# A hybrid encoder layer: the backward scan's end and the output projection in one stage, SiLU in the column stage, sums spread as float32r rows

## The chip, the core and the metric

One core of a Trainium2 chip runs the whole layer as one program. The metric is the device time of one execution in microseconds, the median of three timed runs. TensorE (PE) does the matmuls and, on its own track, the weight loads (PEld); VectorE (DVE), ScalarE (ACT) and GpSimd (POOL) do the elementwise work; the DMA queue used here belongs to SyncE (SP).

## What is computed

The reference is an encoder layer on 2304 rows of width 1024, in float32: 256 rows of a prompt and 2048 of a sample, which are 2 and 16 tiles of 128 rows. One input projection feeds attention heads (512 columns) and a Mamba-2 mixer (512 columns). The outputs of the two stand side by side, go through an output projection, a gated residual and a norm, then through a mixture of experts. What matters here is the mixer and the projection:

```python
xbc = jax.nn.silu(conv(xbc) + conv_b)            # 5 taps along the sequence, 768 channels
xs, Bm, Cm = split(xbc)                          # 8 heads of 64; 2 groups of 64 states
dt  = softplus(dt_raw + dt_bias); A = -exp(a_log)
y_f = ssd_scan(xs, dt[:, :, 0], A[0], Bm, Cm)    # chunks of 128 rows
y_b = flip(ssd_scan(flip(xs), flip(dt[:, :, 1]), A[1], flip(Bm), flip(Cm)))
y   = (y_f + y_b + d_skip * xs) * silu(z)
y   = grouped rmsnorm(y) * norm_g
out = x + gate1 * (concat(attn, y) @ w_out)      # then rmsnorm, shift, scale, router, experts
```

Inside a scan each chunk needs the prefix sums of dt·A along its rows, the exponentials of the differences of these sums between every two rows (the decays), the product of the decays with C·Bᵀ, that product with x·dt, and a state of 64 x 64 a head that is carried from chunk to chunk.

## The kernel before

The program is a row of stages, each a block with its own semaphores; between two of them all engines meet at a barrier. In a block each engine has its own list of instructions in the order in which it was written, and waits on semaphores; nothing reorders them. The order of the calls in each engine's function is therefore the schedule.

**Rows and columns.** The first stage normalises the rows and projects q, k, v, z and dt; z goes to DRAM as it is (`R["z"]`). `columns_phase` projects the 768 channels x, B and C with the channels on the partitions: 5 runs of tiles (2, then four times 4) by 6 blocks of 128 channels, 30 places of up to 24 float32r matmuls. ACT copies each result from PSUM (L714), DVE does the five taps, SP waits for `conv_ready` and stores the result to `R["conv"]` in 3 slots (L683). SP also loads the next run, and slices of w_ada.

**Scan.** After the attention stages `ssm_phase` has x, B and C (2304 columns each) in SBUF. At its start ACT applies SiLU to them (L1211), DVE and PE make the prefix sums of all chunks with three matmuls (L1271 to L1273). Then a loop over 18 chunks runs, the first two and last two written out, the rest in pairs. For each chunk POOL spreads the sums over a diagonal (`diag_sums`, L1168, once for each direction: 8 heads x 128 columns), separates C by group (`split_c`) and scales x (`scale_x`, four instructions). PE turns x, B, C by transposes (`turn`), makes each row's sums visible on all partitions by a product of ones with the diagonals (`spread`, L1291, four float32 passes of 512 columns for the two directions), from which it subtracts by an identity in float32r (L1294), and computes `states`, `carried` (L1308) and `inside` (L1313). ACT copies (L1224, L1225, L1232) and makes the eight exponentials a direction (L1241). DVE makes the chunk's statistics (`stage`, L1379), multiplies the decays by C·Bᵀ (`weights`, L1386), carries the state and adds up y (`add_up`, L1405 to L1408). SP issues nothing in this stage. The states of the backward scan are made here too (L1248), not yet carried; y of all 18 chunks stays in SBUF. PE's order in a chunk is

```python
turn(c + 1, 1 - p)
spread(c + 1, 0)
states(c, p)
carried(c, p)
inside(c, p, 0)
spread(c + 1, 1)
inside(c, p, 1)
```

**Backward sweep.** `back_phase` goes over the chunks from last to first. SP loads z in three parts (L1466) and then w_out (4 MB) into the place of x and B; ACT applies SiLU to z; PE does two matmuls a chunk (L1487); DVE carries the state (L1501, L1506), scales (L1515), adds to y (L1522) and gates with z (L1528). SP stores the gated rows (256 KB a tile) to the right half of `R["mix"]`, in 4 slots.

**Output projection.** `output_phase` goes over the tiles from first to last. SP loads mix rows (`load_mix`, L1607), residual rows, and the constants and router weights (L1626). For a tile: ACT sums squares (`mix_rms`, L1650, then a square root), DVE normalises (`norm_mix`, L1762 and L1764), PE transposes (`turn_mix`, L1694), ACT rounds the transposed tile to float32r (L1668) and DVE takes the rest of it (`rest_mT`, L1769), PE projects with 48 float32r matmuls (rounded by rounded, rounded by rest, rest by rounded; L1724 to L1726; the first tile in float32), DVE makes the gated residual (L1774, L1777), ACT its squares (`h_rms`), DVE the second norm (L1783 to L1785), PE transposes it (`turn_n2`, L1701), ACT copies it, PE multiplies by the router (`route`, L1735). w_out is split once at the stage's start: ACT rounds it in 8 parts, DVE takes the rest (L1804). For tile t SP issues, in this order, the residual rows of t+1, the mix rows of t+2 (which wait until tile t+1 is transposed), the store of h and the store of n2 of t. The next stage begins with SP's load at L1891.

Of the kernel before, what the change touches and what calls it, by code (L numbers as in the profile page):

```python
# [16 lines left out]
P = 128  # L17
# [591 lines left out]
def columns_phase(nc, I, S, R):  # L609
# [6 lines left out]
    OUT = 3  # L616
# [4 lines left out]
    with ctx:  # L621
# [10 lines left out]
        out = sb("conv_out", [P, OUT, CT + 2])  # L632
        wada = sb("w_ada_middle", [P, ADA, MOD_SIDE, MOD_PART])
# [6 lines left out]
        xt_in, stored = [sem(f"run_in{j}") for j in range(2)], [sem(f"conv_stored{j}") for j in range(OUT)]  # L640
        cleared, hi_done, lo_done = sem("conv_cleared"), sem("w_xbc_hi"), sem("w_xbc_lo")
# [14 lines left out]
        def _(sp):  # L656
# [19 lines left out]
            for m in range(len(RUNS)):  # L676
                if m >= 1 and m + 1 < len(RUNS):
                    load_run(m + 1)
                for c in range(XC):
                    n = place(m, c)  # L680
                    sp.wait_ge(conv_ready, n + 1)
# [3 lines left out]
                    if 0 <= i < ADA_SLOTS - ADA:  # L685
                        sp.wait_ge(ada_used, i + 1)
                        load_ada(i + ADA)
            for j in range(NG3 * MOD_SIDE):
                sp.wait_ge(mod_done, j + 1)
                sp.dma_start(R["mod"][:, mod_cols(MOD_FIRST, j)], mrow[side_rows(j), j // MOD_SIDE, :]).then_inc(mod_out, 16)  # L690
            for j in range(OUT):
                sp.wait_ge(stored[j], 16 * len(RUNS) * XC // OUT)
            sp.wait_ge(mod_out, 16 * NG3 * MOD_SIDE)
# [9 lines left out]
        def _(act):  # L703
# [4 lines left out]
            act.wait_ge(cleared, 1)  # L708
            for m in range(len(RUNS)):
                for c in range(XC):  # L710
# [3 lines left out]
                    act.activation(raw[:, c, 4 + CT - width(m):4 + CT], ps[:, c, 0:width(m)], ACT.Copy).then_inc(raw_ready, 1)  # L714

# [388 lines left out]
def ssm_phase(nc, I, S, R):  # L1104
# [6 lines left out]
    ACS, EA, DT, DTDE, CD, NACS = range(6)  # L1111
    with ctx:
# [3 lines left out]
        def sem(name):  # L1116
# [9 lines left out]
        sacs = sb("diag_sums", [P, N2, P])  # L1126
# [15 lines left out]
        loaded, smalls, silu_done = S["ssm_in"], S["ssm_smalls"], sem("silu_done")  # L1142
        prep_a, prep_d, sums_ready, stats_ready, cleared = sem("prep_act"), sem("prep_dve"), sem("sums_ready"), sem("stats_ready"), sem("cleared")
        xs_ready, sacs_ready, sm_ready, turned, xt_ready, cbd_ready = (sem(n) for n in ("xs_ready", "sacs_ready", "sm_ready", "turned", "xt_ready", "cbd_ready"))
        bc_ready, e_ready, g_ready, xd_ready, barred_ready = (sem(n) for n in ("bc_ready", "e_ready", "g_ready", "xd_ready", "barred_ready"))
        st_ready, yof_ready, yd_ready, carry_ready, stb_ready, y_ready, dve_own = (
            sem(n) for n in ("st_ready", "yof_ready", "yd_ready", "carry_ready", "stb_ready", "y_ready", "dve_own"))
        block = ctx.enter_context(nc.Block())

        @block.gpsimd  # L1150
        def _(gp):
            gp.memset(carry[:, :, :], 0.0).then_inc(cleared, 1)
            gp.wait_ge(stats_ready, 1)
            gp.wait_ge(silu_done, XC)
# [8 lines left out]

            def diag_sums(c, d):

                wait_alone(gp, bc_ready, c * 2 + d - 1, S["passed"])
                heads = slice(d * H, (d + 1) * H)
                nc.gpsimd.tensor_tensor(sacs[:, heads, :], S["ident"][:, :].rearrange("p (o n) -> p o n", o=1).to_broadcast([P, H, P]),  # L1168
                                        stats[:, bass.ds(c, 1), ACS, heads].rearrange("p o h -> p (o h)").rearrange("p (h o) -> p h o", o=1).to_broadcast([P, H, P]),
                                        ALU.mult).then_inc(sacs_ready, 1)  # L1170
# [13 lines left out]
            diag_sums(0, 0)  # L1184
            diag_sums(0, 1)
            split_c(1, 1)
            diag_sums(1, 0)
            scale_x(0, 0)
            for c, p in query_tiles(gp, NT):
                if not (isinstance(c, int) and c == NT - 1):  # L1190
                    diag_sums(c + 1, 1)
                    scale_x(c + 1, 1 - p)
                    if not (isinstance(c, int) and c == NT - 2):
                        split_c(c + 2, p)
                        diag_sums(c + 2, 0)

        @block.scalar
        def _(act):
# [18 lines left out]
            act.wait_ge(silu_done, XC)  # L1217
# [50 lines left out]
        def _(pe):  # L1268
# [4 lines left out]
            nc.tensor.matmul(b_y[:, 0:NT * N2], masks[:, 2, :], work[:, 0].rearrange("p c h -> p (c h)"), start=True, stop=True).then_inc(sums_ready, 1)  # L1273

# [30 lines left out]
            def carried(c, p):  # L1305
                wait(pe, y_ready, c)
                wait(pe, carry_ready, c)
# [12 lines left out]
            spread(0, 0)  # L1320
            spread(0, 1)
            for c, p in query_tiles(pe, NT):
                more = not (isinstance(c, int) and c == NT - 1)
                if more:
                    turn(c + 1, 1 - p)
                    spread(c + 1, 0)
# [3 lines left out]
                if more:  # L1330
                    spread(c + 1, 1)
# [3 lines left out]
        def _(dve):  # L1335
# [22 lines left out]
            dve.wait_ge(sums_ready, 3)  # L1358
            nc.vector.tensor_copy(stats[:, :, ACS, 0:H], b_x[:, 0:NT * H].rearrange("p (c h) -> p c h", c=NT))
# [10 lines left out]
            last.then_inc(stats_ready, 1)  # L1370
            dve.wait_ge(stats_ready, 1)
# [30 lines left out]
            def add_up(c, p):  # L1402
# [5 lines left out]
                nc.vector.tensor_tensor(y[:, bass.ds(c, 1), :], yt[:, p].rearrange("p (o n) -> p o n", o=1),  # L1408
                                        xd[:, p, 4, :].rearrange("p (o n) -> p o n", o=1), ALU.add).then_inc(y_ready, 1)
# [16 lines left out]
def back_phase(nc, I, S, R):  # L1426

# [7 lines left out]
    SLOTS, PARTS = 4, 3  # L1435
    with ctx:
        def sb(name, shape, dt=F32):
            return ctx.enter_context(nc.sbuf_tensor(name, shape, dt))

# [1218 lines left out]
```

## Time and profile before

The three timed runs took 3249.34 us in the median (3246.58 to 3250.06). The profiled execution took 3244.3, of which the instructions span 3242.1.

| stage | from, us of the span | to |
|---|---|---|
| scan (`ssm_phase`) | 1416 | 1675 |
| backward sweep (`back_phase`) | 1675 | 1734 |
| output projection (`output_phase`) | 1734 | 2076 |

How to read it: the stages ahead are the input projections (to 549, `columns_phase` from 364) and attention; behind them stand router and experts. Over the span PE is busy 86%, DVE 70%, ACT 47%, POOL 18%, with great differences between the stages. The page's chain of waits names only instructions of the last stage (the last norm and the rows that it reads). In a timeline each row is a start in us from the span's start, a duration in us, the engine, the line, the operation with out<-in, partitions x elements, and in brackets a wait ahead of it and what ended it. A row with xN stands for N instructions in a row. PEclk is the granted clock of TensorE as a share of full speed.

### The profile page before, as it was taken

The numbers are of one execution on the slowest core, as the hardware profiler recorded it, in microseconds if no ns is written. First come the engines' busy times: TensorE is split into PE (matmuls) and PEld (weight loads), VectorE is DVE, ScalarE is ACT, GpSimd is POOL, SyncE is SP. The second block draws the span as 40 slices with busy tenths as digits, with TensorE's granted clock in tenths as the row PEclk, the third lists the DMA queues.
The fourth block names the chain that finished last, engine by engine and source line by source line (L and its number), as shares of the span: only waits on it lengthen the run. The fifth ranks groups of instructions, "written<-read, shape, count | busy, mean of one in ns | idle before, by whom it ended". The sixth has DMA issues, their size and how long they took to land. (4 is left out here: it accounts for less than half of the span.)

```text
span 3242.1 us, 41647 instructions
## 1 busy us (share of the span) xinstructions
PE 2787.6 (86%) x13075; PEld 1943.8 (60%) x13075; DVE 2267.2 (70%) x2349; ACT 1536.5 (47%) x1963; POOL 594.9 (18%) x396
## 2 busy tenths in 40 slices
PE   5999897599999999969974999679999999999930
PEld 3888665344444444436642777567787788777820
DVE  3666555377777777747766444578888888888856
ACT  3444201133333333355542232147777777787744
POOL 0000000000000000028940000023333333333335
PEclk8999898599999999989986999779999999999965
DMA  6544473301101101000034333375688875778357
GB/s 229 182 146 147 183 274 88 127 17 33 29 19 32 29 19 32 14 7 1 0 122 140 123 129 125 117 259 211 240 298 302 301 266 206 252 286 303 125 200 300
DMA packets 228055, 479.18 MB, mean 148 GB/s; under 512 B 21153, under 2 KB 79613, under 8 KB 224925
## 3 DMA queue, kind: packets, MB, share of 16 engines
q1 hardware_dynamic: 212581, 430.70, 38.1%
q0 software_dynamic: 15408, 47.73, 3.8%
q8 instruction: 33, 0.54, 0.1%
q14 instruction: 25, 0.20, 0.0%
q10 hardware_dynamic: 8, 0.01, 0.0%
HBM read 381.61 MB, written 105.16 MB: 150 GB/s over the span
## 5 line engine op out<-in xcount | busy, mean ns | idle before, releaser
L2363 DVE TENSOR_TENSOR weights_rest<-w,weights_rounded 128x2048 fp32r<-128x2048 f32 x315 | 715.9, 2286 | 108.8 <-ACT weights_rounded L2296 108.1
L2296 ACT ACTIVATE weights_rounded<-w 128x2048 fp32r x315 | 602.3, 1921 | 144.3 <-PE ps_up L2218 74.5
L1003 ACT ACTIVATE probs<-ps_scores 128x1024 f32<-128x1024 f32 x260 | 266.2, 1024 | 453.2 <-PE ps_scores L942 451.3
L1040 DVE TENSOR_REDUCE part_max<-ps_max 128x2 f32<-128x1024 f32 (+1 forms) x264 | 318.6, 1207 | 192.4 <-PE ps_max L915 192.4
L2218 PE MATMUL ps_up<-weights_rounded,block_T_rounded 128*128 128x512 f32 x832 | 334.9, 403 | 5.2 <-DVE block_T_rest L2371 5.2
L2218 PE MATMUL ps_up<-weights_rounded,block_T_rest 128*128 128x512 f32 x832 | 325.9, 392 | 0.0
L2218 PE MATMUL ps_up<-weights_rest,block_T_rounded 128*128 128x512 f32 x832 | 324.8, 390 | 0.0
L952 PE MATMUL ps_attn<-probs,v 128*64 128x512 f32 x1040 | 283.5, 624 | 0.0
L1057 DVE TENSOR_TENSOR prob_sums<-prob_sums,probs 128x1024 f32<-128x1024 f32 x192 | 233.6, 1217 | 15.5 <-ACT probs L1003 13.9
L941 PE MATMUL ps_scores<-q_rounded_twice,kT 128*128 128x512 f32 x520 | 234.2, 450 | 4.0 <-ACT q_rest_and_max L995 2.8
L942 PE MATMUL ps_scores<-q_rest_and_max,kT 65*128 65x512 f32 x520 | 207.9, 400 | 0.0
L941 PEld LDWEIGHTS ps_scores<-q_rounded_twice,kT 128*128 128x128 f32 x520 | 98.7, 190 | 172.8 <-ACT probs L1003 108.7
L915 PE MATMUL ps_max<-kT,q_for_max 64*128 64x512 f32 (+1 forms) x264 | 136.4, 517 | 65.9 <-DVE part_max L1040 47.3
L494 PE MATMUL ps_proj<-w_rows_rounded,n_rounded 128*128 128x512 f32 (+1 forms) x432 | 159.6, 370 | 25.3 <-DVE w_rows_rest L535 23.8
L2218 PEld LDWEIGHTS ps_up<-weights_rounded,block_T_rounded 128*128 128x128 f32 x832 | 156.9, 189 | 35.5 <-DVE weights_rest L2363 6.4
L2218 PEld LDWEIGHTS ps_up<-weights_rounded,block_T_rest 128*128 128x128 f32 x832 | 156.5, 188 | 34.1
L2218 PEld LDWEIGHTS ps_up<-weights_rest,block_T_rounded 128*128 128x128 f32 x832 | 157.1, 189 | 29.8
L2218 PE MATMUL ps_y<-weights_rounded,expert_hT_rounded 128*128 128x512 f32 x416 | 170.0, 409 | 4.1 <-DVE expert_hT_rest L2379 2.7
L2174 POOL DMA_INDIRECT block_rows<-scratch_n,block_tokens x55 | 105.9, 1925 | 358.0 <-PE ps_blockT L2209 331.9
L2218 PE MATMUL ps_y<-weights_rounded,expert_hT_rest 128*128 128x512 f32 x416 | 162.9, 392 | 0.0
L2218 PE MATMUL ps_y<-weights_rest,expert_hT_rounded 128*128 128x512 f32 x416 | 162.2, 390 | 0.0
L915 PEld LDWEIGHTS ps_max<-kT,q_for_max 64*128 64x128 f32 x264 | 50.7, 192 | 181.2 <-DVE part_max L1040 101.2
(363 smaller groups left out, 5539.7 us busy)
## 6 DMA issues: line engine op xcount, KB each, us to landing
w<-in_w SPq DMA_DIRECT2D x96, 2048.0 KB, 11.5
n_run<-scratch_n SPq DMA_DIRECT2D x18, 1024.0 KB, 9.5
expert_rows<-scratch_y SPq DMA_DIRECT2D x36, 512.0 KB, 8.4
w_ada_middle<-in_w_ada SPq DMA_DIRECT2D x16, 768.0 KB, 6.7
scratch_n<-n_rounded SPq DMA_DIRECT2D x18, 512.0 KB, 2.7
scratch_n<-n_rest SPq DMA_DIRECT2D x18, 512.0 KB, 3.6
scratch_qT<-qT_stage SPq DMA_DIRECT2D x18, 512.0 KB, 3.8
q_rounded_twice<-scratch_qT SPq DMA_DIRECT2D x36, 256.0 KB, 4.3
```

Source lines behind the costliest of these rows:

```text
L494: last = nc.tensor.matmul(ps_o[:, r, 0:width], a[:, p, k, :], w[:, k, c0:c0 + width], start=(k == 0 and a is nh and w is wh), stop=(k == K ...
L915: last = nc.tensor.matmul(ps_m[:, kv, 0:PART], qm[kv * HD:(kv + 1) * HD, p, h, :], keys[:, k0:k0 + PART], start=True, stop=True)
L941: nc.tensor.matmul(out, kT2[:, kv, cols], qh[:, p, heads, :], start=True, stop=False)
L942: last = nc.tensor.matmul(out, kT1[:, kv, cols], ql[:, p, heads, :], start=False, stop=True)
L952: last = nc.tensor.matmul(ps_o[u * HD:(u + 1) * HD, kv, :, :], S["v"][:, first + k + u, kv * HD:(kv + 1) * HD], pf[:, slot(p, n), u * W:(u ...
L1003: act.activation(pf[:, slot(p, n), :], ps_s[:, n % 2, :], ACT.Exp).then_inc(exp_done, 1)
L1040: nc.vector.tensor_reduce(mx[:, p, :, n // H, n % H], ps_m[:, :, 0:PART], AX.X, ALU.max).then_inc(m_taken, 1)
L1057: nc.vector.tensor_tensor(acc[:, :], acc[:, :], pf[:, slot(p, n), :], ALU.add).then_inc(acc_done, 1)
L2174: gp.indirect_dma_start(xg[:, j, :], None, R["n2"], bass.IndirectOffsetOnAxis(ap=idx[:, j, 0:1], axis=0)).then_inc(xg_in[j], 16)
L2218: done = nc.tensor.matmul(out, a, w, start=first and count == 1, stop=last and count == 3 * len(pairs_of))
L2296: act.activation(split_piece(wh, s), raw_piece(s, buf[0]), ACT.Copy).then_inc(hi_done, 1)
L2363: nc.vector.tensor_tensor(split_piece(wl, s), raw_piece(s, buf), split_piece(wh, s).bitcast(F32), ALU.subtract).then_inc(lo_done, 1)
```

## The change

In `columns_phase` ACT applies SiLU to each result of the taps, one place after its copy from PSUM; SP's store waits for that. z goes through SBUF in the same stage: SP loads a tile in each of 18 places, ACT applies SiLU, SP stores it back two places later. The scan's and the sweep's SiLU are gone.

In `ssm_phase` `diag_sums` is gone. At its start DVE copies the sums of all chunks, PE turns them by three transposes, ACT rounds them to float32r, DVE takes the rest, and SP stores both to a table in DRAM (`R["acs"]`): for each chunk four rows of 8 x 128, sums and rests for each direction. For each chunk SP loads its four rows (16 KB) to four partitions of `sum_rows`, whose others are zero, and `spread` multiplies them by a mask of ones on the direction's two partitions, in float32r. SP also loads w_out at the scan's start, into a place of its own, and stores y of each chunk (2 slots) to `R["mix"]`; the last two chunks stay in SBUF.

`back_phase` and `output_phase` become `mix_phase`, which goes over the tiles from the last to the first, k = 0 to 17, written out without a loop. Each engine's list interleaves the sweep of tiles k+2 and k+3 with the projection of tile k. The first tile is projected in float32r like the others. The block that clears released semaphores (`clear_released`) stands behind the scan.

```diff
@@ columns_phase, SP @@
-                    sp.wait_ge(conv_ready, n + 1)
+                    sp.wait_ge(conv_silu, n + 1)
...
+                    j = n - Z_FIRST
+                    if 0 <= j < NT:
+                        wait(sp, z_out[j % ZS], 16 * (j // ZS))
+                        sp.dma_start(zs[:, j % ZS, :], R["z"][j * P:(j + 1) * P, :]).then_inc(z_in[j % ZS], 16)
...
@@ columns_phase, ACT @@
                     act.activation(raw[:, c, 4 + CT - width(m):4 + CT], ps[:, c, 0:width(m)], ACT.Copy).then_inc(raw_ready, 1)
+                    if place(m, c) >= 1:
+                        silu(place(m, c) - 1)
+                    j = place(m, c) - Z_FIRST - 1
+                    if 0 <= j < NT:
+                        act.wait_ge(z_in[j % ZS], 16 * (j // ZS + 1))
+                        act.activation(zs[:, j % ZS, :], zs[:, j % ZS, :], ACT.Silu).then_inc(z_done, 1)
@@ ssm_phase, SP @@
+            sp.dma_start(S["w_out_raw"][:, :, :], I["w_out"].rearrange("l (k p) n -> p (l k) n", p=P)).then_inc(S["w_out_loaded"], 16)
+            for n, done in enumerate((acs_hi, acs_lo)):
+                sp.wait_ge(done, 1)
+                for g in range(GROUPS):
...
+                    sp.dma_start(dst, sums_T[0:CG * N2, n, g, :].bitcast(F32)).then_inc(acs_stored, 16)
+            sp.wait_ge(acs_stored, 16 * 2 * GROUPS)
...
+            for c, p in query_tiles(sp, NT):
+                if not (isinstance(c, int) and c < 2):
+                    wait_alone(sp, bc_ready, c * 2 - 2, S["passed"])
+                sp.dma_start(rows[0:4, p, :].bitcast(F32), R["acs"][bass.ds(c, 1)].rearrange("o d a n -> (o d a) n")).then_inc(rows_in[p], 16)
+                if not (isinstance(c, int) and c < 2):
+                    store_y(c - 2, p)
@@ ssm_phase, POOL @@
             for c, p in query_tiles(gp, NT):
                 if not (isinstance(c, int) and c == NT - 1):
-                    diag_sums(c + 1, 1)
                     scale_x(c + 1, 1 - p)
                     if not (isinstance(c, int) and c == NT - 2):
                         split_c(c + 2, p)
-                        diag_sums(c + 2, 0)
@@ ssm_phase, ACT @@
-            for c in range(XC):
-                act.wait_ge(loaded[c], 32)
-                v = cT[:, :] if c == XC - 1 else xb[:, c, :]
-                act.activation(v, v, ACT.Silu).then_inc(silu_done, 1)
+            act.wait_ge(acs_turned, 1)
+            act.activation(sums_T[0:CG * N2, 0], b_o[0:CG * N2, 0:GROUPS * P].rearrange("p (g n) -> p g n", g=GROUPS), ACT.Copy).then_inc(acs_hi, 1)
@@ ssm_phase, PE @@
-            def spread(c, d):
-                pe.wait_ge(sacs_ready, c * 2 + d + 1)
+            def spread(c, p, d):
+                if d == 0:
+                    pe.wait_ge(rows_in[p], (c - p) * 8 + 16)
...
-                    nc.tensor.matmul(b_a[:, n * 512:(n + 1) * 512], masks[:, 2, :], sacs[:, d * H + n * 4:d * H + n * 4 + 4, :],
+                    nc.tensor.matmul(b_a[:, n * 512:(n + 1) * 512], pick[:, d, :], rows[:, p, n * 512:(n + 1) * 512],
@@ mix_phase: SP @@
+            load_z(0)
+            load_mix(0)
+            load_z(1)
+            load_mix(1)
...
+            load_z(2)
+            load_mix(2)
+            for k in range(NT + 1):
+                if k + 3 < NT:
+                    load_z(k + 3)
+                    load_mix(k + 3)
...
@@ mix_phase: ACT @@
+            for k in range(NT):
+                if k + 1 < NT:
+                    round_mT(k + 1)
+                if k + 2 < NT:
+                    mix_rms(k + 2)
+                if k >= 1:
+                    take_n2T(k - 1)
+                h_rms(k)
@@ mix_phase: PE @@
+            back(1)
+            turn_mix(0)
+            back(2)
+            for k in range(NT):
+                if k + 1 < NT:
+                    turn_mix(k + 1)
+                if k + 3 < NT:
+                    back(k + 3)
+                project(k)
+                if k >= 2:
+                    route(k - 2)
+                if k >= 1:
+                    turn_n2(k - 1)
@@ mix_phase: DVE @@
+            gate_into(0)
+            dve.wait_ge(decay_ready, SSM_G)
+            carry_into(1)
+            dve.wait_ge(gains_in, 32)
+            scale(1)
+            norm_mix(0)
+            add(1)
+            gate_into(1)
+            carry_into(2)
+            scale(2)
+            rest_of_w(range(KC // 2))
+            rest_mT(0)
+            rest_of_w(range(KC // 2, KC))
+            norm_mix(1)
+            for k in range(NT):
+                add(k + 2)
+                gate_into(k + 2)
+                if k + 1 < NT:
+                    rest_mT(k + 1)
+                carry_into(k + 3)
+                scale(k + 3)
...
+                if k + 2 < NT:
+                    norm_mix(k + 2)
+                residual(k, group(k))
+                if k >= 2:
+                    take_logits(k - 2)
+                norm2(k, group(k))
```

## Rows read from the trace of the kernel before

**Rows 1.** Windows: stretch, length, busy us (instructions) per engine, PEclk, DMA share, GB/s.

```profile
...
400.00:490.00 90.00, 90.00 (x410) 61.68 (x411) 52.69 (x87) 7.88 (x14) 0.00 (x0) 1.00 0.76 278
1480.00:1644.00 164.00, 154.94 (x743) 102.19 (x742) 124.16 (x131) 89.25 (x286) 151.51 (x104) 1.00 0.00 0
1674.00:1734.00 60.00, 20.51 (x68) 8.60 (x68) 43.41 (x87) 9.57 (x4) 0.00 (x0) 0.50 0.61 227
...
1779.00:2060.00 281.00, 260.42 (x1315) 222.24 (x1313) 130.17 (x176) 81.99 (x188) 0.00 (x0) 0.93 0.34 121
```

**Rows 2.** Timeline of a scan chunk: start, us, engine, line, operation, [wait].

```profile
...
1512.99 4.73 POOL L1168 TENSOR_TENSOR diag_sums<-ident,stats 128x1024 f32<-128x1024 f32 x2
...
1513.56 2.41 DVE L1386 TENSOR_TENSOR decays<-decays,chunk_rows_CB 128x1024 f32<-128x1024 f32 x1 [2.00 <-ACT decays L1241]
...
1518.19 0.20 DVE L1379 TENSOR_SCALAR chunk_stats<-stats 128x96 f32 x1
...
1518.94 1.02 PE L1308 MATMUL ps_y_carry<-carry,chunk_C 128*128 128x512 f32 x2
...
1521.53 1.94 PE L1291 MATMUL ps_sums<-diag_sums,masks 128*128 128x512 f32 x4
1522.01 0.29 ACT L1225 ACTIVATE chunk_C<-cT 128x128 f32 x1
```

**Rows 3.** Timeline of the weight loads in the same chunk.

```profile
...
1516.33 0.19 PEld L1294 LDWEIGHTS ps_sums<-barred,ident_rounded 128*128 128x128 f32 x1 [0.24 <-issue]
1516.76 0.19 PEld L1294 LDWEIGHTS ps_sums<-barred,ident_rounded 128*128 128x128 f32 x1 [0.24 <-issue]
1516.99 0.43 PEld L1302 LDWEIGHTS ps_states<-scaled_x,chunk_rows_CB 128*128 128x128 f32 x2
```

**Rows 4.** Timeline of the backward sweep: its start and its long wait.

```profile
...
1674.81 1.58 SPq L1466 DMA_DIRECT2D z_rows<-scratch_z  x3
...
1701.76 0.69 DVE L1528 TENSOR_TENSOR gated<-back_y,z_rows 128x512 f32<-128x512 f32 x1 [7.29 <-DMA scratch_mix<-gated]
```

**Rows 5.** Timeline of the output projection's first 45 us.

```profile
...
1733.92 0.34 SPq L1607 DMA_DIRECT2D mix_rows<-scratch_mix  x1
...
1741.64 13.15 SPq L1626 DMA_DIRECT2D router_w<-in_w_re  x4
...
1743.18 1.94 PE L1694 MATMUL ps_mixT<-ident,mix_rows 128*128 128x128 f32 x8 [18.41 <-DVE mix_rows L1764]
...
1765.50 9.16 DVE L1804 TENSOR_TENSOR w_out_rest<-x_and_B,w_out_rounded 128x1024 fp32r<-128x1024 f32 x8
```

**Rows 6.** Projection: gated residual (first, last start); a wait; timeline of tile and end.

```profile
L1774 DVE TENSOR_TENSOR h_rows<-ps_out,gate_rows x18: 1214/1217/1224, 1777.0 to 2059.2; 128x1024 f32<-128x1024 f32 x18
...
ACT x_and_B L1650 <- DMA mix_rows<-scratch_mix: 126.1, 15, 8.8
...
1858.08 1.03 PE L1701 MATMUL ps_n2T<-ident,n_rows 128*128 128x128 f32 x8
...
1858.95 1.87 PE L1735 MATMUL ps_router<-router_w,n_T 128*128 128x36 f32 x16
...
1862.23 1.94 PE L1694 MATMUL ps_mixT<-ident,mix_rows 128*128 128x128 f32 x8 [1.41 <-DVE mix_rows L1764]
...
2075.72 0.35 SPq L1891 DMA_DIRECT2D rank_triangle<-in_const_rank  x1
```

**Rows 7.** Timeline at the scan's start and in its last chunk.

```profile
...
1421.18 10.18 ACT L1211 ACTIVATE x_and_B<-x_and_B 128x2304 f32<-128x2304 f32 x5
...
1443.14 2.17 ACT L1241 ACTIVATE decays<-ps_sums,chunk_stats 128x128 f32<-128x128 f32 x8 [2.37 <-PE ps_sums L1294]
...
1664.91 1.22 DVE L1386 TENSOR_TENSOR decays<-decays,chunk_rows_CB 128x1024 f32<-128x1024 f32 x1 [2.27 <-ACT decays L1241]
```

**Rows 8.** DMA issues: KB each, median us to landing.

```profile
...
rank_triangle<-in_const_rank SPq DMA_DIRECT2D x1, 64.0 KB, 1.8
...
router_b<-in_b_re SPq DMA_DIRECT2D x1, 16.0 KB, 3.5
```

More of the change, by code:

```diff
@@ L1125, in ssm_phase @@
         cbd = sb("chunk_C_blocks", [P, 2, SSM_G, P])
-        sacs = sb("diag_sums", [P, N2, P])
+        sums_T = sb("sums_T", [P, 2, GROUPS, P], F32R)
+        rows = sb("sum_rows", [P, 2, H * P], F32R)
+        pick = sb("pick_direction", [P, 2, P], F32R)
         sm = sb("chunk_stats", [P, 2, 6, N2])
@@ L1673, in _, with take_n2T, round_mT @@
+            def take_n2T(k):
+                act.wait_ge(n_turned, k + 1)
+                wait(act, r_ready, k)
+                act.activation(n2T[:, :, :], ps_n[:, :, :], ACT.Copy).then_inc(nT_ready, 1)
+            def round_mT(k):
+                act.wait_ge(m_turned, k + 1)
+                wait(act, o_ready, k - 1)
+                act.activation(mTh[:, k % 2], ps_m[:, :, :], ACT.Copy).then_inc(mTh_ready, 1)
+            mix_rms(0)
             act.wait_ge(S["w_out_loaded"], 16)
-            for k in range(KC):
+            for k in range(KC // 2):
@@ L1729, in route @@
-            def route(t, p):
-                pe.wait_ge(nT_ready, t + 1)
-                if isinstance(t, int) and t == 0:
-                    pe.wait_ge(consts_in, 16 * 14)
-                wait(pe, r_taken, t)
-                for k in range(KC):
-                    last = nc.tensor.matmul(ps_r[:, 0:NR], n2T[:, p, k, :], wr[:, k, :], start=(k == 0), stop=(k == KC - 1))
-                last.then_inc(r_ready, 1)
-            pe.wait_ge(S["w_out_loaded"], 16)
-            turn_mix(0, 0)
-            for t, p in query_tiles(pe, NT):
-                first = isinstance(t, int) and t == 0
-                if not is_last(t):
-                    turn_mix(t + 1, 1 - p)
-                if first:
-                    project_first()
-                else:
-                    project(t, p)
-                if not first:
-                    turn_n2(t - 1, 1 - p)
-                if not (isinstance(t, int) and t < 2):
-                    route(t - 2, p)
@@ L1752, in _, with back, turn_mix @@
-            turn_n2(NT - 1, 1)
-            route(NT - 2, 0)
-            route(NT - 1, 1)
+            def back(k):
+                wait(pe, carried, k - 1)
+                wait(pe, scaled, k - 1)
+                wait(pe, r_taken, k - 5)
+                for r, g in groups:
+                    last = nc.tensor.matmul(ps_b[:, g, 0:GW], cT[r, rows(k)], stb[r, k - 1, :], start=True, stop=True)
+                last.then_inc(yo_ready, 1)
+            def turn_mix(k):
+                pe.wait_ge(mn_ready, k + 1)
+                wait(pe, mTh_ready, k)
+                wait(pe, mTl_ready, k)
+                for n in range(KC):
+                    last = nc.tensor.transpose(ps_m[:, n, :], m[:, k % 2, n * P:(n + 1) * P], S["ident"][:, :])
+                last.then_inc(m_turned, 1)
@@ new lines, in route @@
+            def route(k):
+                pe.wait_ge(nT_ready, k + 1)
+                if k == 0:
+                    pe.wait_ge(consts_in, CONSTS)
+                wait(pe, r_taken, k)
+                pe.wait_ge(scaled, min(k + 5, NT - 1))
+                for n in range(KC):
+                    last = nc.tensor.matmul(ps_r, n2T[:, n, :], wr[:, n, :], start=(n == 0), stop=(n == KC - 1))
+                last.then_inc(r_ready, 1)
+            back(1)
+            turn_mix(0)
+            back(2)
```

492 lines of the change are left out of this document (228 added, 264 removed).

## The prediction

> **What bounds the kernel now.** First the windows by stage [rows 1]. In the column stage PE is busy all 90 us at a granted clock of 1.00 and ACT 7.9: PE bounds it. In the scan PE is busy 154.9 of 164 us and POOL 151.5; POOL issues eight instructions a chunk, so 104 of them are 13 chunks of 12.6 us, and PE idles 9.06/13 = 0.70 us in each. The backward sweep (60 us) keeps no engine full, and its clock is 0.50. In the projection PE is busy 260.4 of 281 us, but at a mean clock of 0.93, and DVE 130. Then the timelines, for what ends last inside each stage. Scan chunk [rows 2, 3]: PE runs from one group into the next, and POOL's two diag_sums (4.73) stand just ahead of what PE needs. Backward sweep [rows 4]: 7.29 us of DVE go to a store queued behind the 4 MB load of w_out. Projection [rows 5, 6]: 18 tiles start (2059.2-1777.0)/17 = 16.6 us apart; ACT waits 126.1 us, 8.4 a tile, for mix rows that are asked for too late, and behind that PE waits for the normalised tile. All of it has no other work beside it: sweep, head and tiles stand end to end from 1674.81 to 2075.72, 400.9 us. The chain of waits at the kernel's end reaches only its last stage and is of no use here.
>
> The sum is made against the profiled execution, 3244.3 us (span 3242.1); the median of the timed runs is 3249.34, and I carry the difference over unchanged.
>
> **Column stage: +1.** Added on ACT: 30 SiLU of conv tiles and 18 of z, one table load. A 512-wide pass is near 0.56 (7.88/14), so some 29 us go into an engine that is idle 82 of 90 [rows 1]; PE hides them. The conv store on SP now waits for a SiLU that stands behind the next tile's copy, one place (6.6 us) later; behind it on SP are the loads of w_ada and of the next run, used two places and a run later, so nobody on PE waits. DMA: 18 loads and 18 stores of 256 KB, 9.4 MB, about 78 GB/s while they last, on 278 GB/s at a share of 0.76, so near 356 where 0.76 extrapolates to 366. That is tight: if cover is gone at the three run loads, up to 3 us each. Ends 0 and +9; I take +1, the last SiLU and its later store, since PE showed no idle time at the share of 0.76.
>
> **Scan's start: -5.** Gone: seven SiLU of 2.0 (10.18 for five [rows 7]), 14 us of ACT. They covered the prefix sums on DVE and PE, so what goes is only what ACT was later than those, some 2 us. Added: two copies, three transposes, an ACT copy, a subtraction, six stores, a wait for them, a row load. That is two DMA trips in a row, which no row shows for this size; the nearest landings are 1.8 (64 KB, alone) and 3.5 (16 KB, behind others) [rows 8]. Stores from about 1434.5 and rows by 1441 to 1442 put the first decays at 1443.6 (with 3.5 each at 1446), against 1443.14 [rows 7]. After it POOL has no diag_sums (2.4 each) ahead of the first scale_x, and the first chunk already runs at the new pace. Ends -8 and +4; I take -5. The 4 MB of w_out now load here; at 366 GB/s they need 12 us and are done before the stores.
>
> **Scan's loop: -39.** A float32 pass of 512 columns takes 0.43 (1516.76-1516.33), a float32r one 0.23 (1516.99-1516.76) [rows 3]. spread changes four passes of the first kind into two of the second: 1.26 less, twice a chunk. PE's floor is 12.6-2.5-0.7 = 9.4. POOL loses 4.73 of 11.7 and falls to 6.9. What then ends last is a loop through four engines, read from T = 1518.19, where y is done and the next chunk's statistics start [rows 2]: carried and inside 2.6 (1518.94 to 1521.53), spread 0.9, 0.2 until its sums can be read: T+3.8. ACT is free at 1522.30, T+4.1, so decays (2.17, [rows 7]) end at T+6.3. The weights product takes 2.41 beside POOL [rows 2], 1.22 in the last chunk with POOL idle [rows 7]; POOL, which starts once the statistics are written, about T+0.4, and works for 6.9, now touches its first half only: 1.6. Adding up takes 2.2 (from 1515.97, where that product ended, to T). Together 10.1; ends 9.4 (PE) and 11.0 (2.41 stays). 16 periods times 2.45 is 39. The row load of chunk c+1 is issued when y of c-2 is done and needed 5 to 6 us later, so even 3.5 hides; the store of y has two chunks. Both are new on SP, which did nothing here.
>
> **Sweep and projection in one stage: -87.** The head: 9.3 us from first load to first transposes (1733.92 to 1743.18, [rows 5]) and a gate product, 10. Then DVE, in its written order, does the second tile's sweep (43.4/18 = 2.4 a tile, with carry and wait 3.6), eight w_out splits (9.2), rest 1.2 (a 1024-wide pass, 1217 ns [rows 6]), norm 1.7 (an estimate: the same width in parts, and a reciprocal): 25.7. All that stands before the first projection, since PE transposes tile 1 first (1.94 at the low clock), then back (1) and 48 matmuls, about ten at 0.43 before the clock rises, 13: first projection ends at 41.5. SP issues the router weights (13.15, [rows 5]) ahead of z and mix of tile 2, which land near 26, just when they are wanted. Each further tile costs PE 48 x 0.23 = 11.0, two groups of transposes 0.87 each (1858.08 to 1858.95), route 1.7 (1.87 less the last matmul's way to the end, an estimate) [rows 6], back 0.85 (four passes of half the width, 0.43/2 each): 15.3. DVE has 130.2/17 + 2.4 = 10.1, ACT 82/17 = 4.8, and the mix load is issued more than a tile ahead, so its 8.4 us of waiting go; what is late next is PE itself. I take 15.4, 0.1 for stretches at the low clock. 17 tiles less 4.3 (the first two lack routes and transposes) are 257.5. The tail was 2075.72-2059.2 = 16.5 and has one route less behind the other: 15. Sum 314 for 400.9: -87. Ends: 15.1 a tile and a head of 36 (-98); 16.6 a tile, DVE or loads still ending last (-66). A block that clears semaphores moves to the scan's end, with its barrier in the open: +1, an estimate.
>
> Sum: +1 -5 -39 +1 -87 = -129; 3244.3 becomes 3115, the median 3120.
>
> **Rivals.** (1) PE's clock falls at the wait that the new loop opens in each chunk (10.1-9.4 = 0.7 us, at carried). For it: in the projection a wait of 1.41 was followed by transposes of 1.94, where 1.03 is the pace at full clock [rows 6]. Against it: 0.70 idle a chunk leaves the scan at 1.00 today [rows 1]. Carried, inside and spread at half pace are +3.5 a chunk; in half the chunks +28: 3148, in all 3176. The Trainium skill (TensorE: Matmul & The Clock Gate, "HAM oscillation — how this bites in real kernels") speaks for this rival: a matmul kernel whose groups each end in a wait starts every group cold and pays that anew each time. By it all 16 chunks would pay; the scan's 1.00 beside its small gaps does not agree so far.
> (2) Tiles stay at 16.6, because DVE's longer order (norm of tile k+2 before the residual of k) comes too late for PE: +1.2 x 17 = 20, 3140. For: DVE needs 10.1 plus two waits for ACT's sums a tile. Against: 5 us are left.
> (3) The scan keeps 11.9, only POOL's wait goes, because DVE and ACT fill the chunk: +29, 3149. For: DVE is busy 124.2/13 = 9.6 a chunk. Against: part of that is stretched by POOL.
> (4) Row loads come late. At 8 us a trip each chunk gains 2.5: +40, 3160. The Trainium skill (DMA: Bandwidth & Descriptors, "🎯 Rules for kernel authors") warns that transfers under 64 KB are mostly overhead; these are 16 KB. The trace's 1.8 and 3.5 agree with a fixed price, and by them the loads hide.
> (5) Slower: the clock stays low through the whole scan. PE's 9.4 become 18.8 a chunk, +139: 3259. It decides from 18.2 a chunk on (129/16 = 8.1 more). Against: PE would then have no idle time, and the two stretches in which it has next to none have 1.00 [rows 1].
> That the change does not do what it says: the SiLU, the sweep and the loads only change place, and float32r passes at 0.23 stand in the trace, so only (3) is of that kind.
>
> **How the numbers follow.** Forecast 0.60 (its own range 3098 to 3140), (1) 0.13, (2) 0.12, (3) 0.07, (4) 0.05, (5) 0.03. The range reaches over (2), (3) and half of (1), to 3160; below, the low ends of scan and tiles (-11, -11) are not both likely: 3098. A measurement here can tell some 0.2% (6.5 us) from no change. Slower takes (5) and a little for what I have not seen, 0.04; same 0.01; faster 0.95.
>
> **What would show it.** Chunk statistics 10.1 apart (11.9: rival 3; PEclk under 0.95 in the scan: 1 or 5; PE waiting on sum_rows: 4). Gated residuals 15.4 apart with PE idle under 0.3 a tile; first residual 41 after the stage's first load. PE gap-free in the column stage. A scan that still takes over 12 us a chunk, or a stage of over 340 us, would make this wrong.

## The result and the profile after

The changed kernel takes 3174.18 us in the median of four runs (3170.82 to 3178.07), the kernel before 3247.96 in the runs beside it: a ratio of 0.977 (95% interval 0.975 to 0.979). The direction was forecast, the size was not: 74 us in place of 129, and the time lies above the range (3098 to 3160). The profiled execution spans 3174.6 us, against 3242.1 before: 67.5 less.

Where the stages begin, by SP's queue in the timeline of the changed kernel (start, us, queue, line, operation): first load of w_ada in the column stage, first load of attention, w_out at the scan's start, first z rows of the joined stage, the next stage's first load.

```profile
364.69 0.44 SPq L671 DMA_DIRECT2D w_ada_middle<-in_w_ada  x1
...
578.89 1.39 SPq L900 DMA_DIRECT2D q_for_max<-scratch_qT  x2
...
1450.43 0.40 SPq L1189 DMA_DIRECT2D w_out_raw<-in_w_out  x1
...
1692.63 0.34 SPq L1567 DMA_DIRECT2D z_silu_rows<-scratch_z  x1
...
2006.53 0.34 SPq L1918 DMA_DIRECT2D rank_triangle<-in_const_rank  x1
```

With the same marks in the trace of before (367.54, 549.16, 1416.13, [rows 4] and [rows 6]) this gives a table of the stages:

| stage, us | before | after | difference | forecast |
|---|---|---|---|---|
| up to the column stage | 367.5 | 364.7 | -2.8 | 0 |
| columns | 181.6 | 214.2 | +32.6 | +1 |
| attention | 867.0 | 871.5 | +4.6 | 0 |
| scan | 258.7 | 242.2 | -16.5 | -43 |
| sweep and projection | 400.9 | 313.9 | -87.0 | -87 |
| router, experts, end | 1166.4 | 1168.1 | +1.7 | 0 |

Before the change the scan issues no DMA, so its start (1416.13) is that of its first instruction. The scan's -43 are -5 at the start, -39 in the loop and +1 for a barrier. So the largest term is met to the microsecond, and two terms failed: the columns became a loss, and the scan gave less than half.

**Columns.** Windows of the changed kernel, as in [rows 1]: the same stretch of the column stage, then a stretch of the scan's loop, the scan's last chunk, and the tiles of the joined stage.

```profile
400.00:490.00 90.00, 73.58 (x325) 49.18 (x325) 38.29 (x63) 16.38 (x30) 0.00 (x0) 0.96 0.74 251
1506.00:1645.00 139.00, 119.23 (x642) 91.73 (x641) 100.34 (x122) 82.86 (x265) 84.85 (x72) 0.93 0.07 24
1667.00:1692.00 25.00, 20.29 (x85) 15.13 (x84) 12.02 (x18) 6.85 (x22) 5.23 (x5) 0.71 0.03 11
1768.00:1990.00 222.00, 222.00 (x1193) 184.50 (x1192) 144.69 (x212) 68.67 (x161) 0.00 (x0) 1.00 0.41 144
```

In the first row PE is busy 73.6 of 90 us, where it was busy all of them before. ACT is busy 16.4 and the DMA share is 0.74, below the 0.76 of before: no engine and no queue is full. The timeline of one place shows what ends last:

```profile
424.30 0.62 ACT L727 ACTIVATE conv_out<-conv_out 128x512 f32<-128x512 f32 x1
...
424.95 0.33 SPq L686 DMA_DIRECT2D scratch_conv<-conv_out  x1
...
425.32 0.43 SPq L671 DMA_DIRECT2D w_ada_middle<-in_w_ada  x1
...
425.79 0.45 SPq L694 DMA_DIRECT2D z_silu<-scratch_z  x1
...
430.67 1.03 PE L750 MATMUL ps_mod_middle<-w_ada_middle,csilu 128*2 128x512 f32 x6 [1.26 <-DMA w_ada_middle<-in_w_ada]
431.29 0.63 ACT L740 ACTIVATE z_silu<-z_silu 128x512 f32<-128x512 f32 x1 [6.37 <-DMA z_silu<-scratch_z]
...
431.83 0.58 ACT L734 ACTIVATE conv_in<-ps_columns 128x512 f32<-128x512 f32 x1
...
432.31 0.62 ACT L727 ACTIVATE conv_out<-conv_out 128x512 f32<-128x512 f32 x1
```

The reader can go round: SiLU of a conv tile (424.30), the store that waits for it, the w_ada load and the z load behind it on SP (425.79), the landing, for which ACT waits 6.37 us, the SiLU of z (431.29), the next copy (431.83), the next SiLU (432.31). One round is 432.31 - 424.30 = 8.0 us, where PE needs 6.6 for a place. PE runs ahead until it waits too: its w_ada is loaded by the same SP, at the same pace. From the list of waits of the column stage (total us, times, longest):

```profile
PE ps_mod_middle L750 <- DMA w_ada_middle<-in_w_ada: 27.4, 11, 8.4
```

**Scan.** From the timeline, around a slow pair of chunks: POOL's work, the wait of PE that it causes, and PE's passes behind an earlier wait of the same kind.

```profile
1506.72 1.42 PE L1348 MATMUL ps_sums<-sum_rows,pick_direction 128*128 128x512 f32 x2
1506.82 0.38 SPq L1187 DMA_DIRECT2D scratch_mix<-y  x1
...
1508.79 2.62 PE L1359 MATMUL ps_states<-scaled_x,chunk_rows_CB 128*128 128x512 f32 x4
...
1511.45 2.18 DVE L1459 TENSOR_TENSOR carry_decayed<-carry,chunk_stats 64x256 f32<-64x256 f32 x2 [4.76 <-PE ps_states L1359]
...
1520.99 0.38 SPq L1187 DMA_DIRECT2D scratch_mix<-y  x1
1521.00 2.18 ACT L1293 ACTIVATE decays<-ps_sums,chunk_stats 128x128 f32<-128x128 f32 x8 [2.20 <-DVE chunk_stats L1444]
1521.12 5.22 POOL L1237 TENSOR_TENSOR scaled_x<-chunk_rows_CB,chunk_stats 128x512 f32<-128x512 f32 x4 [6.01 <-DVE chunk_stats L1444]
...
1526.30 1.04 POOL L1237 TENSOR_TENSOR scaled_x<-chunk_rows_CB,d_skip 128x512 f32<-128x512 f32 x1
...
1527.30 1.59 POOL L1226 TENSOR_TENSOR chunk_C_blocks<-cT,masks 128x256 f32<-128x256 f32 x1
...
1529.12 0.65 PE L1337 MATMUL ps_rows<-ident,chunk_xB 128*128 128x128 f32 x4 [2.79 <-POOL chunk_C_blocks L1226]
...
1530.83 0.37 SPq L1187 DMA_DIRECT2D scratch_mix<-y  x1
...
1542.53 0.37 SPq L1187 DMA_DIRECT2D scratch_mix<-y  x1
```

The stores of y mark the chunks: 14.2 us, then 9.8, then 11.7. POOL starts x of the next chunk when the statistics are there (1521.12), and only behind it separates C (done at 1528.9), for which PE's transposes wait 2.79 us. Before the change the same wait was short:

```profile
1525.87 0.32 PE L1281 MATMUL ps_rows<-ident,chunk_xB 128*128 128x128 f32 x1 [0.20 <-POOL chunk_C_blocks L1160]
```

After the change a wait of 2.6 to 2.8 us stands in every second chunk, eight in all, and the clock falls behind six of them. Behind the one at 1505.11 the spread takes 1.42 (0.81 at full clock) and the states 2.62 (1.88), and DVE waits 4.76 for the states. Behind the one shown, at 1529.12, and one at 1621.24 the clock stays at 1.00: the next chunk takes 11.7 us, where behind the five others in the loop it takes 13.1 to 14.2. The granted clock of the loop is 0.93, where it was 1.00 [rows 1].

At the scan's end, the last products inside the chunk, after the change and (second fence) before:

```profile
1680.86 2.03 PE L1367 MATMUL ps_y_carry<-carry,chunk_C 128*128 128x512 f32 x2 [2.31 <-DVE y L1474]
...
1682.68 6.93 PE L1372 MATMUL ps_y_diag<-scaled_x,decays 128*128 128x64 f32 x32
```

```profile
1668.36 1.12 PE L1308 MATMUL ps_y_carry<-carry,chunk_C 128*128 128x512 f32 x2 [2.31 <-DVE y L1408]
...
1669.33 3.68 PE L1313 MATMUL ps_y_diag<-scaled_x,decays 128*128 128x64 f32 x32
```

The same wait of 2.31 stands before both. After the change the products behind it run at half the pace, before at the full one. After the change PE had also waited 2.6 us ahead of its transposes in the same chunk (1666.02), which it had not before; that this is why the clock falls at the end is not shown, and experiment 5 speaks against it.

**Joined stage.** The gated residual in the trace by line, as in [rows 6]:

```profile
L1780 DVE TENSOR_TENSOR h_rows<-ps_out,gate_rows x18: 1224/1225/1227, 1735.5 to 1991.5; 128x1024 f32<-128x1024 f32 x18
```

The first one (1735.47 in the timeline) comes 1735.47 - 1692.63 = 42.8 us after the stage's start, the others (1991.5 - 1735.5)/17 = 15.06 apart (16.6 before), and 15.0 are left behind the last. PE is busy all 222 us of the fourth window above, at a clock of 1.00.

### The profile page after: what moved, and what is told of

Its sections match the earlier page's. It is cut to its first block and busy times, and to the rows that moved or that the text cites. A ratio compares the mean times of both kernels' runs of the same rounds, so it can differ in the third digit from the quotient of the medians.

```text
span 3174.6 us, 41351 instructions
## 1 busy us (share of the span) xinstructions
PE 2738.4 (86%) x13022; PEld 1931.9 (61%) x13022; DVE 2252.9 (71%) x2353; ACT 1537.8 (48%) x2002; POOL 512.4 (16%) x365
## 5 line engine op out<-in xcount | busy, mean ns | idle before, releaser
L1084 DVE TENSOR_TENSOR prob_sums<-prob_sums,probs 128x1024 f32<-128x1024 f32 x192 | 233.7, 1217 | 15.4 <-ACT probs L1030 13.9
```

Source lines behind the costliest of these rows:

```text
L1084: nc.vector.tensor_tensor(acc[:, :], acc[:, :], pf[:, slot(p, n), :], ALU.add).then_inc(acc_done, 1)
```

## The experiments

Eight kernels ran, each beside runs of the kernel before on the same chip. From each trace these measures are used: the stages by the marks of the table above; for the column stage also the time from the first to the last start of its matmuls; the pace of the scan, which is the mean distance of its 16 stores of y (15 steps); and the scan's end, the time from the last of these stores to the next stage.

**1. z one place later on ACT.** One number changes:

```diff
-                    j = place(m, c) - Z_FIRST - 1
+                    j = place(m, c) - Z_FIRST - 2
```

> ACT applies SiLU to a tile of z one place later than in the changed kernel (place j+6 instead of j+5), so its load has a place more to land; nothing else differs. Theory (a ring in the column stage: silu, SP's store and loads 1.4 us, landing 5.4, SiLU of z, next copy, silu: 7.9 us a place where PE needs 6.6): the ring opens, places return to 6.6 us but for the three loads of a run; the column stage, now 209 us from its first load to the next stage, loses 23 to 31, and the time goes from 3174 to about 3148. Rival (the 9.4 MB of z are too much for the DMA queue beside w_ada and the runs): places stay near 7.9, time within 5 of 3174.

3146.02 us (3141.87 to 3157.86), ratio 0.971 (0.968 to 0.973). ACT's wait for z by the list of waits, of the changed kernel and (second fence, with PE's wait for w_ada) of this one, then this one's window of the column stage:

```profile
ACT z_silu L740 <- DMA z_silu<-scratch_z: 117.0, 18, 13.5
```

```profile
ACT z_silu L740 <- DMA z_silu<-scratch_z: 31.9, 12, 7.9
...
PE ps_mod_middle L750 <- DMA w_ada_middle<-in_w_ada: 2.9, 2, 1.8
```

```profile
400.00:490.00 90.00, 88.18 (x401) 59.51 (x399) 49.98 (x84) 22.91 (x41) 0.00 (x0) 1.00 0.92 325
```

ACT waits 32 us in place of 117, PE waits 2.9 us for w_ada in place of 27.4 and is busy 88.2 of 90, and the column stage is 185.9 in place of 214.2. The DMA queue now moves 325 GB/s, with the same work: it was not full, it was asked late. The ring is shown, the rival (the loss of 30 us is too many bytes) is out.

**2. C separated first.** Two lines change places in POOL's list:

```diff
+                    if not (isinstance(c, int) and c == NT - 2):
+                        split_c(c + 2, p)
                     scale_x(c + 1, 1 - p)
-                    if not (isinstance(c, int) and c == NT - 2):
-                        split_c(c + 2, p)
```

> POOL separates C of chunk c+2 ahead of scaling x of chunk c+1, instead of behind it; nothing else differs. Theory (in every second chunk PE waits 2.8 us for the separated C, and its clock then falls for the following chunk, where states take 2.6 instead of 1.9 and hold up DVE): the wait goes, the scan's clock rises from 0.94 to 1.00, chunks of 9.9 us in place of 11.4 on average, 24 us less in the loop and up to 6 at its end: 3146 to 3152. Rival (another wait of the same length takes its place, since scaling x is then later by the 0.6 to 1.6 us of the separation): chunks stay at 11 or more, 3165 to 3175.

3147.35 us (3146.45 to 3152.27), ratio 0.970 (0.969 to 0.972). The windows of the loop and of the end, then from the list of waits the one of PE's passes in the loop:

```profile
1507.00:1645.00 138.00, 128.58 (x742) 97.55 (x742) 112.65 (x140) 96.31 (x308) 107.23 (x83) 1.00 0.08 28
1645.00:1663.00 18.00, 12.41 (x77) 9.48 (x76) 12.37 (x19) 5.72 (x20) 6.27 (x5) 0.95 0.04 15
```

```profile
PE ps_y_carry L1367 <- DVE y L1474: 9.9, 14, 0.8
```

The clock is 1.00, the pace 9.89 us in place of 11.38, and the end 17.5 in place of 25.0. The wait for C is gone; what is left is 9.9/14 = 0.7 us a chunk at carried, the place and the size that the prediction had for the loop.

**3. Both edits.**

> Both edits together: z's SiLU one place later in the column stage, C separated first in the scan. Both theories: the gains add, 3174 - 26 - 26 = 3122, close to the 3120 that was predicted. Rival of either: one of the two gains is missing, 3146 to 3152; of both: 3165 or more.

3120.79 us (3118.20 to 3122.99), ratio 0.962 (0.960 to 0.963). Columns 185.5, scan 212.2, joined stage 314.1. The gains add. With the two faults mended the kernel stands where the forecast for the unmended one stood (3120).

**4. No z in the column stage.** The 18 loads, SiLUs and stores are left out.

> The changed kernel with no z in the column stage: 18 loads, SiLUs and stores of z left out (so SiLU of z is left out of the computation); the SiLU of the conv results and SP's later store stay. Theory (the ring through z's load): PE has its 6.6 us a place and the stage is within 3 us of the 184 it had before; 3143. Rival (the conv's SiLU, and with it SP's later store and later w_ada load, is what holds PE): more than half of the loss of 30 stays, 3160 or more.

3273.61 us, which can't be compared: without the SiLU of z other values reach the router, and what stands behind it takes 1298 us in place of 1168. The column stage can. Its matmuls by line (first and last start), without z, and in the fences behind it after the change and before:

```profile
L761 PE MATMUL ps_columns<-n_run,w_xbc_rounded x480: 282/389/583, 370.9 to 540.0; 128*128 128x512 f32 x128, 128*128 128x256 f32 x32
```

```profile
L763 PE MATMUL ps_columns<-n_run,w_xbc_rounded x480: 282/389/796, 369.0 to 569.4; 128*128 128x512 f32 x128, 128*128 128x256 f32 x32
```

```profile
L736 PE MATMUL ps_columns<-n_run,w_xbc_rounded x480: 281/389/579, 371.9 to 540.8; 128*128 128x512 f32 x128, 128*128 128x256 f32 x32
```

169.1 us without z, 200.4 with it, 168.9 before. So the SiLU of the conv tiles and SP's later store cost 0.2, as the prediction had it; all the rest is z. With z one place later it was 172.0: 3 us stay.

**5. PE kept at work in the wait.** To separate the wait from the clock, float32 matmuls with a result that nobody reads stand ahead of the transposes that wait, in every second chunk; POOL's order stays that of the changed kernel:

```diff
                 if more:
+                    if p == 0 and not (isinstance(c, int) and c == 0):
+                        for n in range(20):
+                            nc.tensor.matmul(b_c[:, 3 * P:4 * P], S["ident"][:, :], S["ident"][:, :], start=True, stop=True)
                     turn(c + 1, 1 - p)
```

> The changed kernel with 20 float32 matmuls of 128 columns added on PE (about 2.2 us, into PSUM columns that nobody reads), just ahead of the transposes for which PE waits 2.8 us in every second chunk; POOL's order, and so the wait itself, stays. Theory (most of the loss is the clock's fall behind the wait): states are back at 1.9 us, the chunk behind the wait goes from 14 or 12 to about 11, the loop loses 13 to 20 us and the last chunk up to 6: 3148 to 3161, scan clock 1.00. Rival (the wait itself is the loss, the clock only a sign of it): 3170 to 3178. If the added work lengthens PE's path instead, above 3178.

3177.75 us (3174.98 to 3179.60), ratio 0.979 (0.977 to 0.981).

```profile
1524.06 4.68 PE L1387 MATMUL ps_B_CB<-ident 128*128 128x128 f32 x40
...
1528.58 0.60 PE L1337 MATMUL ps_rows<-ident,chunk_xB 128*128 128x128 f32 x4
```

Inconclusive: each matmul is two passes, so the 20 took 4.68 us, longer than the wait that they were to fill, and the transposes came later than POOL's work (done at 1526.7). The pace was 11.50, at a clock of 1.00. One thing it does show: the last products of the scan took 6.93 us all the same (at 1682.59, behind a wait of 2.31), though the clock had stayed at 1.00 from the loop up to that wait and PE had not waited ahead of its transposes. So the fall at the scan's end does not need the waits for C.

**6. The same with 10 matmuls.**

> The changed kernel with 10 added float32 matmuls instead of 20, since 20 took 4.7 us (two passes each, 0.117 a pass) and so delayed the transposes by 1.9 us behind the end of POOL's work: 10 take 2.3 and fit into the wait of 2.8. POOL's order and its wait stay. With 20 the clock stood at 1.00 and a pair of chunks took 23.3 us. Theory (the clock's fall is one part of the loss, the late transposes the other): clock 1.00, a pair takes 23.3 - 1.9 = 21.4, a chunk 10.7 for 11.4, the loop loses 11 of the 23 us that the separation moved ahead saved, the last chunk up to 6: 3157 to 3164. Rival (all of the loss is the wait): 3171 or more; other rival (all of it is the clock): 3146 to 3152.

3162.95 us (3161.01 to 3164.58), ratio 0.973 (0.972 to 0.975), inside what the theory said and outside both rivals. The loop's window, then from the timeline the added work with the rest of the wait, and the last chunk:

```profile
1506.00:1645.00 139.00, 131.28 (x805) 105.53 (x805) 111.17 (x127) 86.65 (x280) 94.91 (x77) 1.00 0.07 26
```

```profile
1527.66 2.45 PE L1387 MATMUL ps_B_CB<-ident 128*128 128x128 f32 x20
1530.55 0.65 PE L1337 MATMUL ps_rows<-ident,chunk_xB 128*128 128x128 f32 x4 [0.44 <-POOL chunk_C_blocks L1226]
...
1674.03 1.13 PE L1367 MATMUL ps_y_carry<-carry,chunk_C 128*128 128x512 f32 x2 [2.31 <-DVE y L1477]
1675.00 3.68 PE L1372 MATMUL ps_y_diag<-scaled_x,decays 128*128 128x64 f32 x32
```

PE still waits for C until the same point, and does useless work in between, yet the pace goes from 11.38 to 10.79 and the end from 25.0 to 19.3; the last products keep the full clock behind the very same wait of 2.31. The scan stage is 242.2 in the changed kernel, 227.7 here, 212.3 with C separated first: of the 29.9 us, 14.5 were the clock's fall (8.8 over the 15 steps of the loop, 5.7 at the end) and 15.4 the late transposes. The changed kernel's own trace agrees for the loop: where its clock stayed up behind the wait, the next chunk took 11.7 us, as the chunks do here (11.71). That the added work is what kept the clock up at the end is not shown, since in experiment 5 it did not.

**7. Earlier statistics.** On the kernel of experiment 3, to see what the loop at 9.9 us hangs on. DVE's and PE's lists change:

```diff
                 if more:
                     weights(c + 1, 1 - p, 0)
                     weights(c + 1, 1 - p, 1)
+                    if not (isinstance(c, int) and c == NT - 2):
+                        stage(c + 2, p)
                 add_up(c, p)
...
                 carried(c, p)
+                if more:
+                    spread(c + 1, 1 - p, 1)
                 inside(c, p, 0)
-                if more:
-                    spread(c + 1, 1 - p, 1)
                 inside(c, p, 1)
```

> On the kernel with both edits (3121): DVE copies the statistics of chunk c+2 (all but the one that adding up y needs) ahead of adding up y of chunk c, and PE spreads the second direction's sums ahead of the first product inside the chunk. Theory (with both faults gone the loop through ACT, PE and DVE from y to y bounds the scan at 9.95 us, and exponentials that start 2 us earlier take it under PE's own 9.27): chunks of 9.3 to 9.4, 16 times 0.6, 3121 becomes 3111. Rival (DVE or POOL, which then work at the same time, hold it): chunks stay at 9.8 to 10, 3118 to 3123.

3112.05 us (3111.81 to 3114.40), ratio 0.959 (0.957 to 0.961). The time is the one expected, but not for the reason given: the pace is 9.72, not 9.3, and the scan stage 210.4 in place of 212.2. Of the rest, 4.2 us are in attention (867.8 in place of 872.0), which the edit doesn't touch. The rival is nearer, by the loop's window and a row of the timeline:

```profile
1454.00:1608.00 154.00, 149.82 (x847) 110.72 (x846) 148.73 (x175) 108.78 (x351) 123.75 (x95) 1.00 0.08 28
```

```profile
1529.82 1.03 DVE L1444 TENSOR_SCALAR chunk_stats<-stats 128x64 f32 x1
```

DVE is busy 148.7 of 154 us, next to PE's 149.8: the loop through the engines is gone and DVE fills the chunk. The moved copy of the statistics, 0.20 us before, takes 1.03 where it now stands, beside POOL's scaling.

**8. The same with z two places later.**

> The last kernel with z's SiLU two places later than in the changed kernel instead of one, and a fourth slot for z. Theory (the 3 us that the column stage still has above the kernel before are waits for z behind the loads of the runs): column matmuls from first to last in 169 instead of 172 us, 3108 if the earlier statistics work, 3118 if not. Rival: they stay at 172.

3120.59 us (3111.60 to 3121.49), ratio 0.960 (0.959 to 0.962). The rival: the column matmuls take 173.6 us, no less than the 172 of one place. The last 3 us that z costs there are not ACT's waits for its loads, of which 1.8 us are left. They lie mostly on PE: it waits twice for w_ada, 2.8 us here and 2.9 in experiment 1, where the kernel before has no such wait. Why these two loads land later stays open. Of the 9.5 us between the spans of this profile and the last, 5.0 are in attention (872.8).

## Why the prediction missed, step by step

**Columns: the step failed (+1, with ends 0 and +9; measured +32.6).** The prediction priced ACT's 29 us of SiLU and the bytes of z, and both are right: ACT is far from full, and the queue took 325 GB/s in experiment 1. What it left out is a trip. It looked behind SP's later store ("the loads of w_ada and of the next run ... so nobody on PE waits") and not at ACT's own list, where the SiLU of a z tile stands ahead of the next copy, while its load is issued only behind the SiLU before it. Here ACT's SiLU of z waited 6.37 us for its load, and the copy and the SiLU that stand behind it on ACT waited with it. SP's issues and a landing of 5.4 us (the median of 14 z loads) were thereby on the path of the 18 places with z, and at the loads of a run ACT waited up to 13.5 us. PE paid at the very loads of w_ada that the prediction had dismissed, with 27.4 us of waiting. The bound of +9 was from PE's cover, not from this ring. The Trainium skill (DMA: Bandwidth & Descriptors, "🎯 Rules for kernel authors") says to issue a DMA early, compute, and wait for it late; experiment 1 agrees: with the wait one place later, 28 us of the column stage came back.

**Scan's start: met in sign (-5, measured -2.6).** The second chunk's statistics come 35.1 us after the stage's start in place of 37.7. The row loads are no issue: PE waits 3.4 us for them once, ahead of the first spread, and never in the loop, so rival 4 is out.

**Scan's loop: the step failed (-39; measured -21).** Between the second and the last chunk's statistics stand 182.0 us in place of 203.0; with C separated first it is 159.6, 43 less. So the path through four engines and its 10.1 us were near: experiment 2 runs at 9.89 with the predicted 0.7 us at carried. The step that failed is "POOL ... falls to 6.9": the sum was near (84.85 us for 12 chunks in the loop's window, 7.1 each), but not where its parts stand. With diag_sums gone nothing else moved in POOL's list, so the separation of C for chunk c+2 still stood behind the scaling for c+1, which waits for statistics that are written only when y is done; and PE's transposes wait for that separation. Before, PE reached its transposes late enough that this wait was 0.2. A faster PE met it; POOL's part in the 2.79 is small, since C is separated 8.3 us behind the start of the statistics (1520.63 to 1528.89), 7.4 before (1518.19 to 1525.63).

**Rival 1 came true, at another place and in every second chunk.** It put the wait at carried, 0.7 us; at that wait the clock stays at 1.00 (experiment 2). At the 2.8 us in front of the transposes it fell behind six waits of eight, and the half pace cost 14.5 us in the loop and at the end (experiment 6), about half of the 28 that the rival had. By the rule of the Trainium skill that the prediction weighed (TensorE: Matmul & The Clock Gate, "HAM oscillation — how this bites in real kernels"), groups that end in a wait start cold each time. The trace agrees for six of the eight waits of 2.8, and does not for the other two, nor for those of 0.7. The 2.31 ahead of the last products went both ways: full clock before the change and in experiment 6, half after it and in experiment 5. What decides it stays open. That the measured 3174 lies beside the 3176 that this rival gives for all chunks is chance, since 32.6 us of it are the loss of the columns.

**The scan's end: missing from the sum (+1 for the barrier; measured +7.1).** From the last chunk's statistics to the next stage 25.1 us in place of 18.0. Experiment 6 gets 5.7 of that back with the clock alone; what makes the clock fall there stays open.

**Sweep and projection: met (-87; measured -87.0).** The head took 42.8 (41.5), a tile 15.06 (15.15 over the 17), the tail 15.0 (15). That the total is met so closely is partly luck: the head's +1.3 and the tiles' -1.5 cancel. The waits for mix rows are gone, and PE is what is late next, with no idle time. Rival 2 (tiles stay at 16.6) is out.

**Rivals 3 and 5.** The scan kept 11.4, near the 11.9 of rival 3, but not because DVE and ACT fill the chunk: in experiment 2 they do the same work in 9.9. The clock never stayed low through the whole scan, so rival 5 is out.

Attention (+4.6) and the other stages (-2.8, +1.7) are not touched by the change. Attention took 866.4 to 868.0 us in four of the nine profiles beside this one and 871.5 to 873.2 in the other five. Kernels with the change show both, so the +4.6 need not be its effect; it adds to the doubt of any single time, and the verdicts above go by stages.

## What to carry to other kernels

When a DMA's result is used by an engine with an in-order list, price the trip and not only the bytes and the busy time: find the instruction that waits, what stands behind it on its engine, and whether the load is issued behind that same work. When an instruction is taken off an engine, write its remaining list down again with what each part waits for, since a small one that used to be ready in time may now stand behind a wait. And a wait of PE can cost twice, by its own length and by a clock that falls behind it: here the loop took 22 us more than with C separated first, and 8.8 of them went with work that nobody needed.

## What was not expected of the hardware

The sample's attention begins behind a stretch of low clock (0.50 over the 40 us ahead of the windows below), and how soon PE has its full clock there differs from run to run with the same instructions. The windows of 20 us in the changed kernel and (second fence) in experiment 1:

```profile
672.70:692.70 20.00, 18.39 (x58) 8.63 (x58) 7.95 (x8) 6.14 (x6) 0.00 (x0) 0.63 0.05 14
692.70:712.70 20.00, 19.07 (x70) 7.81 (x68) 16.21 (x15) 6.64 (x7) 0.00 (x0) 0.91 0.00 0
```

```profile
645.50:665.50 20.00, 17.91 (x71) 7.76 (x69) 13.45 (x12) 8.19 (x8) 0.00 (x0) 0.96 0.00 1
665.50:685.50 20.00, 19.38 (x86) 9.21 (x86) 15.95 (x17) 7.32 (x8) 0.00 (x0) 1.00 0.00 0
```

PE is busy alike, 18 to 19 of 20 us, at a clock of 0.63 and 0.91 in one and of 0.96 and 1.00 in the other; attention took 871.5 and 866.4. The other surprise is the copy of statistics in experiment 7: 1.03 us for 64 columns beside POOL's scaling, where the copy of 96 columns ahead of that scaling took 0.20.
